# Convolution mixer rebuilt around channel-major tiles, with the taps spread over three engines

**Profiler page.** The page is one execution under the profiler, slowest core; times in us unless marked ns, Lnnn a source line. Parts: engine busy times, 40 slices in busy tenths (PEclk is TensorE's granted clock), DMA queues, the critical chain, the costliest instruction groups (busy, mean ns, idle before and its releaser), DMA issues.

```text
span 3383.9 us, 52114 instructions
## 1 busy us (share of the span) xinstructions
PE 3241.0 (96%) x19557; PEld 2829.1 (84%) x19557; DVE 1929.2 (57%) x2827; ACT 1640.0 (48%) x2462; POOL 209.1 (6%) x263
## 2 busy tenths in 40 slices
PE   6999999998999999999999999899989998999999
PEld 5977989976998978897987897788889877887797
DVE  5556546565555654655556556565565455655663
ACT  4445444445444435544445545554354455445552
POOL 1011000000001000101000102000000000002100
PEclk9999999999999999999999999999999999999999
DMA  6654655642555653465654564335534540555364
GB/s 202 191 179 133 199 188 183 195 154 89 166 188 179 192 175 96 151 197 170 194 184 142 182 195 159 109 129 188 181 125 166 188 144 13 171 188 169 114 205 149
DMA packets 409070, 551.69 MB, mean 163 GB/s; under 512 B 33936, under 2 KB 255200, under 8 KB 408896
## 3 DMA queue, kind: packets, MB, share of 16 engines
q1 hardware_dynamic: 405152, 536.10, 49.5%
q0 software_dynamic: 2912, 10.48, 1.0%
q10 hardware_dynamic: 832, 2.74, 0.2%
HBM read 548.15 MB, written 1.05 MB: 162 GB/s over the span
## 4 chain that ended last, share of the span: by engine, by line
PE 85%; DVE 9%; ACT 3%; issue 1%; DMA 1%; POOL 0%; SPq 0%; DVEq 0%; ACTq 0%
PE G L792 15%; PE G L796 15%; PE G L793 15%; PE G L893 11%; PE G L895 11%; PE G L894 11%; DVE ring_lo_sb L1849 3%; PE T L768 2%; PE G L1292 1%; PE S L989 1%; PE O L1017 1%; ACT ring_hi_sb L1355 1%; DVE act_hi_sb L1863 1%; DVE act_lo_sb L1873 1%; DVE x_sb L2031 0%
## 5 line engine op out<-in xcount | busy, mean ns | idle before, releaser
L1849 DVE TENSOR_TENSOR ring_lo_sb<-ring_sb,ring_hi_sb 128x1024 fp32r<-128x1024 f32 (+1 forms) x996 | 1201.5, 1224 | 640.3 <-ACT ring_hi_sb L1355 622.6
L1355 ACT ACTIVATE ring_hi_sb<-ring_sb 128x1024 fp32r<-128x1024 f32 (+1 forms) x1028 | 1056.6, 1044 | 701.2 <-DMA ring_sb<-ffn_w_down 222.9
L893 PE MATMUL G<-act_hi_sb,ring_hi_sb 128*128 128x256 f32 x3072 | 858.3, 279 | 0.0
L894 PE MATMUL G<-act_lo_sb,ring_hi_sb 128*128 128x256 f32 x3072 | 855.3, 278 | 0.0
L895 PE MATMUL G<-act_hi_sb,ring_lo_sb 128*128 128x256 f32 x3072 | 855.2, 278 | 0.0
L792 PE MATMUL G<-ring_hi_sb,hid_hi_sb 128*128 128x512 f32 x1456 | 582.7, 400 | 13.3 <-DVE hid_hi_sb L1882 6.5
L793 PE MATMUL G<-ring_lo_sb,hid_hi_sb 128*128 128x512 f32 x1456 | 578.6, 397 | 0.0
L895 PEld LDWEIGHTS G<-act_hi_sb,ring_lo_sb 128*128 128x128 f32 x3072 | 576.8, 188 | 0.0
L893 PEld LDWEIGHTS G<-act_hi_sb,ring_hi_sb 128*128 128x128 f32 x3072 | 576.6, 188 | 0.0
L894 PEld LDWEIGHTS G<-act_lo_sb,ring_hi_sb 128*128 128x128 f32 x3072 | 575.8, 187 | 0.0
L796 PE MATMUL G<-ring_hi_sb,hid_lo_sb 128*128 128x512 f32 x1248 | 493.3, 395 | 0.0
(11 more groups left out here) (253 smaller groups left out, 2652.7 us busy)
## 6 DMA issues: line engine op xcount, KB each, us to landing
ring_sb<-ffn_w_gate_up SPq DMA_DIRECT2D x704, 256.0 KB, 3.9
ring_sb<-ffn_w_down SPq DMA_DIRECT2D x352, 256.0 KB, 3.7
ring_sb<-mlp_w_up SPq DMA_DIRECT2D x256, 256.0 KB, 3.6
ring_sb<-mlp_w_down SPq DMA_DIRECT2D x256, 256.0 KB, 3.7
ring_sb<-a_w_in SPq DMA_DIRECT2D x48, 256.0 KB, 4.0
ring_sb<-sb_w_in SPq DMA_DIRECT2D x48, 256.0 KB, 3.9
ring_sb<-moba_w_in SPq DMA_DIRECT2D x48, 256.0 KB, 4.1
ring_sb<-w_mem_kv SPq DMA_DIRECT2D x32, 256.0 KB, 4.0
```

Of the source, the lines that this page charges most:

```text
L893: mm(dst, hi, act_hi[:, kt, :], start=(kt == 0 and f == 0), stop=False, skip_group_check=True)
L894: mm(dst, hi, act_lo[:, kt, :], start=False, stop=False, skip_group_check=True)
L1355: fn(ring_hi[:, s_, :, 0:w], ring[:, s_, :, 0:w], ACT.Copy).then_inc(hi_ready, 1)
L1849: v.tensor_tensor(ring_lo[:, s_, :, 0:w], ring[:, s_, :, 0:w], ring_hi[:, s_, :, 0:w], ALU.subtract).then_inc(lo_ready, 1)
```

**Old kernel.**

| what | value |
|---|---|
| time, median of 3 runs | 3392.83 us (3386.37 to 3398.27) |
| profiled execution, own time | 3385.6 us |
| its span | 3383.9 us |
| TensorE matmul busy | 3241.0 us (96%) |
| VectorE busy | 1929.2 us (57%) |
| ScalarE busy | 1640.0 us (48%) |
| GpSimd busy | 209.1 us (6%) |

**Task.**

```python
def _conformer_conv_mixer(h, w_in, dw_w, dw_b, ln_g, ln_b, w_out):
    a, b = jnp.split(h @ w_in, 2, axis=-1)
    u = a * jax.nn.sigmoid(b)
    u = lax.conv_general_dilated(u, dw_w[:, None, :], window_strides=(1,),
                                 padding=[(CONV_WIDTH - 1, 0)],
                                 dimension_numbers=('NWC', 'WIO', 'NWC'),
                                 feature_group_count=D_MODEL) + dw_b
    mu = jnp.mean(u, axis=-1, keepdims=True)
    var = jnp.mean(jnp.square(u - mu), axis=-1, keepdims=True)
    un = (u - mu) * lax.rsqrt(var + NORM_EPS) * ln_g + ln_b
    return jax.nn.silu(un) @ w_out
```

**Patch.** The input projection takes its chunks by pairs: chunk `d` holds 256 columns of the value half and the 256 columns of the gate half that belong to them, so that the gate is applied straight from PSUM and `proj` is not used. Chunks 2 and 3 are computed channel-major (weights as the stationary operand), and their gated product is written directly into `conv_in`. Tiles 0, 1, 3 and 4 are convolved on VectorE, in two pairs and unrolled, tile 2 on GpSimd with a multiply and an add for each tap, and tiles 5, 6 and 7 on TensorE. The mean is taken channel-major by a product with a matrix of ones, the tiles are centred where they lie, ScalarE squares them, TensorE sums the squares, GpSimd takes the inverse root, TensorE spreads it over the partitions, and VectorE scales. The output projection starts its first token half as pairs of channel tiles come out of SiLU.

```diff
-CONV_ORDER = (0, 2, 1, 3)
-CONV_PE = 3
+CONV_VECTOR = ((0, 1), (3, 4))
+CONV_POOL = 2
+CONV_PE = 5
...
+# TensorE
+                opening(n, g)
+                turn_hidden(0, True, tb, 0, 0, g + 1)
+                turned_half(0, 0, True, n + 2 * CHUNK_UNITS, g + 1)
+                turn_hidden(1, True, tb + 1, 0, 0, g + 2)
+                turned_half(1, 0, True, n + 2 * CHUNK_UNITS, g + 1)
+                turned_chunk(1, True, n + 3 * CHUNK_UNITS, g + 2)
...
+                for k in range(CONV_PE, KT - 1):
+                    taps(k)
+                bank = t_open(c["T"])
+                prepared()
+                mean([*CONV_VECTOR[0], *range(CONV_PE, KT - 2)])
+                taps(KT - 1)
+                pe.wait_ge(pool_tile, 1)
+                mean([CONV_POOL, KT - 2])
+                prepared()
+                mean([*CONV_VECTOR[1], KT - 1]).then_inc(t_full, 1)
...
+# VectorE
+                taps(one, 0, 6)
+                ahead(n + 4 * CHUNK_UNITS)
+                product(2, 0)
...
+                taps(one, 6, 9)
+                product(2, 1)
+                taps(one, 9, 15)
+                product(3, 0)
+                taps(one, 15, 21)
+                product(3, 1)
+                taps(one, 21, CONV_W)
+                summed()
...
+                ahead(c["unit"] + 4)
+                taps(two, 0, CONV_W)
+                summed()
...
+                for a_ in range(2):
+                    tiles = conv_acc[:, 4 * a_:4 * a_ + 4, :]
+                    v.scalar_tensor_tensor(tiles, T[m % 2][:, 0:SEQ].unsqueeze(1).to_broadcast([P, 4, SEQ]), -1.0 / D,
+                                           tiles, ALU.mult, ALU.add).then_inc(centred, 1)
...
+                ahead(c["unit"] + RING)
...
-                taps(EARLY_TAPS, CONV_W)
-                    layer_stats(t, nrm[:, t, :], D, HALF)
-                    layer_norm(t, nrm[:, t, :], ymix[:, t, :]).then_inc(mix_ready, 1)
...
+# GpSimd
+                pool.wait_ge(tile_in, 1)
+                scaled(0, total, conv_cols[:, 0, k:k + 1])
+                scaled(1, conv_odd[:, 1, :])
+                for tap in range(2, CONV_W):
+                    scaled(tap, conv_odd[:, tap % 3, :])
+                    pool.wait_ge(p_link, base + 2 * tap - 2)
+                    added(tap - 1).then_inc(p_link, 1)
```

More of the change, by code:

```diff
@@ L200, in build @@
         conv_acc = sb("conv_acc", [P, KT, SEQ], over="hid_hi", skip=8 * TILE)
+        conv_odd = sb("conv_odd", [P, 3, SEQ], over="hid_hi")
         rope_tmp = sb("rope_tmp", [P, TT, 4, SEQ], over="hid_hi", skip=14 * TILE)
@@ L300, in build @@
         conv_ready = sem("conv_ready")
+        tile_in = sem("tile_in")
+        pool_tile = sem("pool_tile")
+        centred = sem("centred")
+        squares_in = sem("squares_in")
+        var_in = sem("var_in")
+        spread = sem("spread")
+        scaled_in = sem("scaled_in")
         gelu_ready = sem("gelu_ready")
@@ L513, in down_groups @@
             return ([head % CHUNK_UNITS] if head % CHUNK_UNITS else []) + [CHUNK_UNITS] * (head // CHUNK_UNITS) + [6]
-        conv_sums = [G[:, t, h, 0:SEQ] for t in range(TT) for h in range(2)] + [S[:, 0, :]]
+        conv_sums = [S[:, 0, :], O[:, 0, :], G[:, 0, 0, 0:SEQ]]
         diag_groups = [(k, i, min(DIAGS, CONV_W - i)) for k in range(CONV_PE, KT) for i in range(0, CONV_W, DIAGS)]
@@ L668, in _ @@
                 elif kind == "conv":
-                    for d in CONV_ORDER:
-                        plain_chunk(a["conv_w_in_2"][0], d * HALF, HALF, c["unit"])
-                        c.up("unit", CHUNK_UNITS)
+                    for d in range(4):
+                        pieces(a["conv_w_in_2"][0], [(d * SEQ, SEQ), (D + d * SEQ, SEQ)])
                     down(a["conv_w_out_2"][0], KT)
@@ L954, in down @@
                 c.up("g")
[L956 to L964, removed]
             def turn_qk(h):
@@ L1275, in conv @@
             def conv():
-                def turn_gated(half):
-                    for t in range(TT):
[L1279 to L1306, removed]
+                n, g = c["unit"], c["g"]
@@ new lines, in conv, with taps @@
+                opening(n, g)
+                tb = c["T"]
+                turn_hidden(0, True, tb, 0, 0, g + 1)
[3 more added lines that the diff above has]
+                turned_chunk(1, True, n + 3 * CHUNK_UNITS, g + 2)
+                c["unit"], c["g"], c["T"] = n + 4 * CHUNK_UNITS, g + 4, tb + 2
+                def taps(k):
+                    pe.wait_ge(g_taken[k % 2], g + k // 2 + 1)
+                    if k - CONV_PE >= 2:
+                        pe.wait_ge(g_taken[k - CONV_PE - 2], g + 3)
+                    for at, (k_, first, n_taps) in enumerate(diag_groups):
+                        if k_ != k:
+                            continue
+                        pe.wait_ge(diag_ready, at + 1)
+                        for tap in range(first, first + n_taps):
+                            last = mm(conv_sums[k - CONV_PE], diags[:, at % 2, tap - first, :],
+                                      conv_in[:, k, tap:tap + SEQ], start=(tap == 0), stop=(tap == CONV_W - 1))
+                        last.then_inc(mix_full, 1)
@@ new lines, in mean @@
+                def mean(tiles):
+                    for k in tiles:
+                        if k >= CONV_PE:
+                            pe.wait_ge(conv_ready, k - CONV_PE + 1)
+                        last = mm(bank[:, 0:SEQ], ones, conv_acc[:, k, :], start=(k == 0), stop=(k == KT - 1))
+                    return last
+                for k in range(CONV_PE, KT - 1):
[3 more added lines that the diff above has]
+                mean([*CONV_VECTOR[0], *range(CONV_PE, KT - 2)])
@@ new lines, in conv @@
+                taps(KT - 1)
[3 more added lines that the diff above has]
+                mean([*CONV_VECTOR[1], KT - 1]).then_inc(t_full, 1)
+                c.up("T")
+                bank = t_open(c["T"])
+                for a_ in range(2):
+                    pe.wait_ge(squares_in, a_ + 1)
+                    for k in range(4):
+                        for t in range(TT):
+                            last = mm(bank[:, t:t + 1], hid_cols[:, a_, k, t * P:(t + 1) * P], ones[:, 0:1],
+                                      start=(a_ + k + t == 0), stop=(a_ + k == 4), skip_group_check=True)
@@ new lines, in conv @@
+                last.then_inc(t_full, 1)
+                c.up("T")
+                bank = t_open(c["T"])
+                pe.wait_ge(spread, 1)
+                mm(bank[:, 0:SEQ], ones, diags[:, 0, 0:TT, :].rearrange("p t n -> p (t n)"), start=True, stop=True)\
+                    .then_inc(t_full, 1)
+                c.up("T")
+                n = c["unit"]
+                for ks in (range(2), range(2, KT)):
+                    for t in range(TT):
+                        pe.wait_ge(g_taken[t], c["g"])
+                        for k in ks:
+                            if t == 0:
+                                if k % 2 == 0:
+                                    pe.wait_ge(mix_ready, c.up("mix"))
+                                unit_split(n + k)
+                            ts = slice(t * P, (t + 1) * P)
+                            for h in range(2):
+                                hi_products(G[:, t, h, :], HID_PAIR, k, ts, (n + k) % RING, h, HALF, k == 0)
+                                last = lo_product(G[:, t, h, :], HID_PAIR, k, ts, (n + k) % RING, h, HALF, k == KT - 1)
+                            if t == TT - 1:
+                                last.then_inc(unit_used, 1)
+                        if t == 0 and ks[-1] == KT - 1:
+                            last.then_inc(first_done, 1)
@@ L1309, in _ @@
+                c.up("unit", KT)
+                c.up("g")
             pe.wait_ge(consts_in, LOADED)
@@ L1470, in normed @@
                 c.up("T", 4)
[L1472 to L1480, removed]
             def copy_qk(h, j):
@@ L1763, in _, with gate, channels @@
                     normed()
[L1765 to L1776, removed]
+                    n, ch, tb = c["unit"], c["chunk"], c["T"]
+                    def gate(d, t):
+                        if t == 0:
+                            act.wait_ge(first_done, ch + d + 1)
+                        else:
+                            act.wait_ge(unit_used, n + (d + 1) * CHUNK_UNITS)
+                        fn(gated[:, d % 2, t, 0:SEQ], G[:, t, d % 2, SEQ:2 * SEQ], ACT.Sigmoid).then_inc(gated_ready, 1)
+                    def channels(d):
+                        bank = t_read(tb + d)
+                        copy_t(conv_in[:, 2 * d:2 * d + 2, PAD:PAD + SEQ],
+                               bank[:, :].rearrange("p (k s) -> p k s", k=2), tb + d)
                     def diagonal(g):
@@ L1785, in diagonal @@
                         ins.then_inc(diag_ready, 1)
-                    linear(2 * D, {1: lambda: sigmoids(0), 2: lambda: channels(0)}, lead=2)
+                    ahead(n + RING)
+                    gate(0, 0)
+                    gate(0, 1)
```

(145 more changed lines are left out.)

25 lines of the change are left out of this document (14 added, 11 removed).

**Predicted.** TensorE's taps set the pace before; after, three engines end close together, VectorE last near 2825. The output projection starts 22 us earlier, 20 kept, so 3392.8 becomes 3373 us, range 3360 to 3388.

**Effect.** The kernel needs nearly the same time, 0.41% less.

The changed kernel took 3372.23 us (median of 16 runs, 3360.97 to 3384.4) beside 3386.47 us for the kernel before in the same comparison (16 runs). The ratio is 0.9959, with a 95% interval of 0.9946 to 0.9973: 13.9 us faster, 9 to 18. The profiled execution took 3367.5 us, with a span of 3365.7 us.

What follows compares the result with a forecast made beforehand.

Steps and rivals of the forecast that it cites:

- TensorE gives up two of its five tiles and is through about 27 us earlier: TensorE's taps: 93 instead of 155 at 0.43 us each, 40 us instead of 67, ending near 2820.
- The input projection costs the same: Input projection ahead of the taps: no change in its cost from the new chunks.
- A tap costs VectorE 0.43 us, four tiles 53 us: VectorE's multiply-adds: 124 at 0.43 us, 53 us of its 72 us of work, ending near 2825 as the last engine.
- GpSimd takes 0.9 us for each of 61 instructions: GpSimd's tile of 256 columns: 61 instructions at about 0.9 us, 55 us, from about 2763 to 2820.
- a GpSimd slowed by VectorE: Strongest way to no gain: GpSimd's 61 instructions at 1.5 us beside VectorE, tile at about 2855, time about 3400 us.
- The new normalisation takes 15 us, with four low parts in its way: Serial chain from mean to split after the taps: 15 us again, with four low parts (4.9 us) on VectorE.
- The output projection costs 1 us more at a lower clock: Output projection after the normalisation: perhaps 1 us more at a lower clock, starting near 2841 instead of 2863.

**Why the forecast time held, and which steps missed.**

The forecast was 3373 us, 20 us under 3392.8; the time was 3372.23 us, but the kernel before was itself 6.4 us lower over 16 runs than over its first three, and the gain was 13.9 us. That the two differences cancel is luck: the absolute number is better than the reasoning behind it.

The gain comes from the taps ending earlier, and VectorE, slowed by GpSimd, decides how much. Counted from the start of the mixer, the last tap of all came at 125.6 us before, on TensorE, and at 109.5 us after, on VectorE: 16.1 us gained. The normalisation behind it took 19.1 us instead of 15.3 and gave 3.7 back, and the output projection took 0.6 us less; together 13.0 us.

- **TensorE gives up two of its five tiles and is through about 27 us earlier.** It held, and more: its last tap came 35.1 us earlier in the mixer (90.5 instead of 125.6 us). 62 taps at 0.43 us are 27 us of that; most of the rest is the next step.
- **The input projection costs the same.** It missed, by 7 us to the good up to TensorE's last tap. With the old split of the taps put back (three tiles on VectorE, five on TensorE, none on GpSimd) and all else new, TensorE's last tap came at 118.8 us instead of 125.6 and the mixer took 7.0 us less than before. Before, TensorE came to its first tap 54 us into the mixer, and from there to its last tap were 71 us, 2.8 of them a wait for ScalarE's diagonals; with the old split put back it was 50 and 69 us. The gate from PSUM, and two chunks that need no copy and no turn, stand between the two; they were only tried together. So about half of the 13.0 us gained in the mixer is there without spreading the taps.
- **A tap costs VectorE 0.43 us, four tiles 53 us.** This is the step that failed. With GpSimd at work a tap took 0.63 us; alone it took 0.40. The price was read from a trace in which GpSimd stood still during the taps. The 124 taps took 68.1 us instead of 53, and the four low parts among them 5.94 instead of 4.9. The last tap came only 6.5 us later than forecast (109.5 against 103 us), which is luck too: VectorE came to the first of its low parts for this stretch 3 us earlier than forecast (23.8 against 27 us) and then waited 0.4 us instead of 4. With GpSimd idle after two taps of its tile, VectorE's last tap came 19.4 us earlier and the kernel took 3348.65 us, ratio 0.9902, with every other instruction of VectorE and TensorE as it was: GpSimd's work is the main cause of what the gain fell short of.
- **GpSimd takes 0.9 us for each of 61 instructions.** It was 1.06 us on average (64.4 us). GpSimd also started 6 us earlier than forecast, at 34.9 us instead of 41, and so ended at 99.3 us, near the 98 us forecast and 10 us before VectorE. The forecast saw the risk at the wrong end: it named a GpSimd slowed by VectorE, and the one that lost most was VectorE.
- **The new normalisation takes 15 us, with four low parts in its way.** It took 19.1 us, and the low parts were not in the way: they ended at 2834.6, the variance came at 2836.9. What was: TensorE had waited 17 us for the two others and then worked at a granted clock of 0.50, 1.2 GHz. The last six records of the mean took 2.92 us and the squares 6.96 us. With the old split put back, where TensorE is last, these took 1.29 and 4.47 us, the chain took 14.9 us, and there the low parts did end last. So 15 us was right for that run, but not for every chain that comes straight off TensorE's taps: with tile 2 moved to TensorE the squares ran at 1.2 GHz after a wait of only 2.5 us, and the chain took 17.7 us. Why the clock fell there stays open.
- **The output projection costs 1 us more at a lower clock.** It missed by a little: 24.6 us against 25.3 us before. Its first products ran at the low clock in both (for about 4 us).

Summed up, forecast to measured start of the output projection: 119 us became 128.5, of which 6.5 us are VectorE and 3 us the chain (19.1 us against the 16 between the two forecast positions).

What does not stand is the idea that the split across three engines is a gain in itself. Against the old split it was worth 6.0 us in the mixer. Without GpSimd both other homes for its tile did better: 146.6 us on TensorE and 146.1 us on VectorE, against 153.2. That rests on the trace of one execution of each; the kernels took 3369.35 and 3367.11 us against 3372.23, with intervals that overlap.

That GpSimd's work slows the taps is shown. That the memory they both read is the reason fits three things and was not isolated: multiplies alone slowed a tap from 0.40 to 0.50 us, multiplies and adds to 0.63, and VectorE's gate products, with only one of their two inputs in SBUF, kept their 0.41 us beside either. No run had GpSimd work without reading SBUF.

The Trainium skill, page "SBUF — State Buffer", section "Who interferes with whom", says that a VectorE instruction with two inputs in SBUF contends with a GpSimd instruction that reads SBUF. The tap is such an instruction, and 0.63 us against 0.40 agrees. The same page of the Trainium skill, section "SBUF: two separate sides", says that the one that starts first has the shared ports for its whole instruction and the other fully blocks. GpSimd's first instruction fits that, with 4.71 us beside four low parts of 4.63. The taps show less than that, if the span in the profile is taken for the whole instruction: beside GpSimd instructions of 0.84 and 1.09 us back to back VectorE still did three taps in 1.89 us, which is 1.2 us of work at 0.40 us each, and the slowest tap of a stretch took 0.95 us. So here the measurement decides. Spans of GpSimd in a profile are rough, and the runs do not show for how long the ports were held.

**What to carry to other kernels.**

Before work is put on an idle engine, ask what it shares with the engine that sets the end: a price read from a trace in which the other stood still is a price without contention. Compare what the helper takes off with what it costs; here a tile of 11.5 us on VectorE cost it 19.4 us when GpSimd did it. And when a stage is rebalanced so that TensorE waits at its end, expect the serial chain that follows to run at 1.2 GHz; here that was 19.1 us instead of 14.9, and in a run without the long wait 17.7.

**What the runs showed of the hardware.**

- VectorE multiply-adds on 128x256 float32 with both inputs in SBUF: 0.40 us each alone, 0.50 beside GpSimd multiplies, 0.63 beside GpSimd multiplies and adds. A subtraction of 128x1024 went from 1.16 us (4.63 us for four) to 1.49 us (5.94 us for four).
- VectorE products of 128x256 with one input in PSUM and one in SBUF: 0.41 to 0.42 us with GpSimd idle, 0.41 to 0.42 beside it.
- GpSimd on 128x256 float32: 1.09 us for a multiply by a column, 0.84 us for an add, with VectorE busy beside it. Its first instruction took 4.71 us beside four VectorE subtractions of 4.63 us together.
- 60 VectorE taps that each wait for the tap two places back took 23.84 us, 0.40 us each, quicker than the old loop's 0.53 us with its gaps. 30 taps of a single tile, each waiting for the one just before, took 15.59 us, 0.52 us each (the third tile with the old split put back).
- A wait of TensorE of 2.5 us was followed by the low clock in one run (0.50 in the squares with tile 2 on TensorE) and not at once in two others (granted clock 0.86 with GpSimd idle after two taps and 0.87 with the old split put back, over wait and squares together).
